# Moving the second trunk one head ahead and splitting the query chunks in a decoder block with expert retrieval

## The chip, the cores and the metric

The kernel runs on one core of one Trainium2 chip, in float32 throughout. The metric is device time in microseconds (us) of one launch. Beside the times there is one execution under the hardware profiler. The engines are PE (TensorE: matmuls; PEld is its loading of weights), DVE (VectorE), ACT (ScalarE), POOL (GpSimd, which issues the indirect DMAs here) and SP (SyncE, which issues the plain ones).

## What is computed

A decoder block on 512 tokens of width 1024. The residual stream goes through (1) a mixer of latent attention (8 heads) beside chunkwise retention (4 heads), (2) cross-attention to 256 memory tokens (4 heads) and (3) an expert layer; a norm stands ahead of each, and one at the end. The expert layer, cut from the reference:

```python
q = (t @ w_pq).reshape(T, PEER_HEADS, 2, PEER_DKEY // 2)          # 8 heads, two halves of 128
s = jnp.einsum('thpd,pkd->thpk', q, sub_keys)                     # 128 keys for each half
top_s, top_i = lax.top_k(s, PEER_TOPK)                            # 16 of each half
cand = top_s[:, :, 0, :, None] + top_s[:, :, 1, None, :]          # 16 x 16 pairs
best_s, best_c = lax.top_k(cand.reshape(T, PEER_HEADS, 256), PEER_TOPK)
expert = i1 * PEER_KEYS + i2                                      # 16 of 16384 experts a head
gate = jax.nn.softmax(best_s, axis=-1)
act = gelu(einsum('thkd,td->thk', u_experts[expert], t))
out = einsum('thk,thkd->td', gate * act, v_experts[expert])
```

## The kernel before, in words

The 512 tokens are four blocks of 128, in two groups (0, 1) and (2, 3). Each group goes through a *trunk* (input products, attention, retention, output product, cross-attention, its output product) and then a *key choice*. The expert layer counts 32 *heads*: number n = 8 x block + head. A head has 32 rows to fetch for each token, 16 of u and 16 of v; one fetch brings one row of 1024 floats for each of 128 tokens.

**Steps.** A head is 33 steps (HEAD_STEPS): 16 dots of a u row with the token (DVE, L1260), one step that makes the gelu on ScalarE (L936 to L939) and the product gate x gelu / sum on DVE (L1267), and 16 v rows. A v row is either added by DVE (L1275) or by PE as a product with a diagonal matrix (L529) that ScalarE builds (L946); PE_SHARE says how many of the 16 go to PE, 11 for heads 0 to 6 and 15 to 23, and 8 for the others. PE lags the plan by five steps (PE_LAG).

**The order is written out by hand.** Each engine runs one program in order. Places in the trunk and the key choice carry a call of `hook`; `step_plan` gives every place a range of steps in proportion to SHARES, so expert steps are woven into other work. Before the change the 16 heads of blocks 0 and 1 are spread from the first key choice of group 0 to the third place of the key choice of group 1; heads 16 to 23 (EARLY) over the rest of that key choice and the late places; heads 24 to 31 run in a plain loop. The key choice has 32 places, four for each of its eight heads, and the places of group 1's are numbers 54 to 85.

**The key choice.** For each head h PE makes a query chunk (`columns_product`, L607: two halves of 128 columns, 16 products of 128x256 in all, 32 records in the trace), ScalarE empties both halves from PSUM (L899), PE makes the scores of the two blocks (L828, tile `ps`), DVE picks the 16 best keys of each half (`choose_keys`, L1327 to L1335) and then the 16 best pairs (`choose_pairs`, L1340 to L1365). The last instruction of `choose_pairs` writes the expert numbers, and POOL may then fetch. ScalarE makes the gates from the best scores (`gates`, L965 and L966); DVE waits for that inside `choose_pairs` to invert their sum (L1363). For the second block of a group the pairs are chosen later: at eight places of the next trunk (LATE), or at eight late places at the end.

On PE the order of the key choice is: chunk h, scores of head h-1 for the first block, three places, scores for the second block, one place. On ScalarE: empty chunk h, one place, gates of head h-1, three places. On DVE: keys of the first block, a place, pairs with a place in between, a place, keys of the second block, a place.

**Fetching.** POOL walks through all 1024 rows in order (`gathers`, L1593). Each takes a *space* from a ring and waits until its last row has been used (`slot_free`). The ring has 17 spaces, and others for part of the time: two of h_sb up to row X_UNTIL (then x is loaded again, `reload_x`), six of the keys and values of the attention from row KV_FROM (when the last attention is done), four of the memory's keys and values from row XKV_FROM (when the last cross-attention is done). SP loads the weight chunks into a ring of three slots; a slot is free when the last product of its chunk is done.

Of the kernel before, what the change touches and what calls it, by code (L numbers as in the profile page):

```python
# [21 lines left out]
P = 128  # L22
# [8 lines left out]
GROUPS = ((0, 1), (2, 3))  # L31
# [14 lines left out]
X_UNTIL = 300  # L46
KV_FROM = 296
XKV_FROM = 500
# [10 lines left out]
FINAL_FROM = NBLK * PH - 2  # L59
LAG = 2  # L60
# [192 lines left out]
def step_plan():  # L253
# [11 lines left out]
    for g, blocks in enumerate(GROUPS):  # L265
        heads = PH * len(blocks)
        where = places[g][starts[g]:]
        if g + 1 < len(GROUPS):
            where = where + places[g + 1][:starts[g + 1]]
        else:  # L270
            heads = EARLY
        total = heads * HEAD_STEPS
        first = blocks[0] * PH * HEAD_STEPS
        whole, seen, done = sum(share for *_, share in where), 0.0, 0
        for gg, i, share in where:
            seen += share
            upto = round(total * seen / whole)
            plan[(gg, i)] = range(first + done, first + upto)
            done = upto
# [34 lines left out]
def build_trunk(nc, t, out, consts):  # L314
# [9 lines left out]
    with ExitStack() as ctx:  # L324
# [176 lines left out]
        def _(pe):  # L501
# [96 lines left out]
            def columns_product(g, kind, n, blocks, tag, src):  # L598
# [5 lines left out]
                for i in range(2):  # L604
# [4 lines left out]
                    ins.then_inc(tl.full[0], 1)  # L609
                release(g, kind, n, tl)  # L610
# [27 lines left out]
            for g, blocks in enumerate(GROUPS):  # L638
# [178 lines left out]
                for h in range(PH + 1):  # L817
                    if h < PH:
                        columns_product(g, "pq", h, blocks, ("pq", g), "f_t")
                        if h == 0:  # L820
                            hook(g)
                    if h >= 1:
                        for i in range(2):
                            pe.wait_ge(*tile(("pq", g), h - 1, i).free)
                        for j, b in enumerate(blocks):
                            tl = open_tile(("ps", h - 1, b))
                            for i in range(2):
                                ins = pe.matmul(tl.ap[:, i * KEYS:(i + 1) * KEYS],  # L828
                                                xq_t[:, (h - 1) % 2, i, j * P:(j + 1) * P], sk[:, i, :],
                                                start=True, stop=True)  # L830
                            ins.then_inc(tl.full[0], 1)
                            for _ in range(1 if j else 3):
                                hook(g)
# [56 lines left out]
        def _(act):  # L890
# [93 lines left out]
            for g, blocks in enumerate(GROUPS):  # L984
# [169 lines left out]
                for h in range(PH + 1):  # L1154
                    if h < PH:
                        for i in range(2):
                            tl = tile(("pq", g), h, i)
                            act.wait_ge(*tl.full)
                            empty(tl, xq_t[:, h % 2, i, 0:nb * P], tl.ap[:, 0:nb * P])
                        if h == 0:  # L1160
                            hook(g)
                    if h >= 1:
                        hook(g)
                        gates(h - 1, blocks[0])
                        for _ in range(nb + 1):
                            hook(g)
# [20 lines left out]
        def _(dve):  # L1187
# [66 lines left out]
            def expert_step(head, b, step):  # L1254
# [8 lines left out]
                elif step == TOPK:  # L1263
                    dve.wait_ge(gelu_ready, head + 1)
# [72 lines left out]
            def choose_pairs(h, b, slot, between=None):  # L1337
# [4 lines left out]
                pairs = cand.rearrange("p a b -> p (a b)")  # L1342
                link(nc.vector.max(best[:, 0:8], pairs))
# [4 lines left out]
                if between:  # L1348
# [13 lines left out]
                dve.wait_ge(soft_ready.sem, b * PH + h + 1)  # L1362
                link(nc.vector.reciprocal(gate_scale[:, b * PH + h:b * PH + h + 1],  # L1363
                                          gate_sum[:, b * PH + h:b * PH + h + 1]))
# [273 lines left out]
```

## Time and profile before

| | |
|---|---|
| median of 3 runs | 1874.5 us (1873.56 to 1874.55) |
| the profiled execution's own time | 1873.32 us |
| its span, first to last instruction | 1870.2 us |
| busy: PE, DVE, POOL, ACT | 1299.2, 1306.0, 1005.8, 400.4 us |
| granted clock of PE, mean | 0.846 |
| read from HBM | 619.88 MB, of it 537.99 MB by the expert rows' queue |

No engine is busy throughout, so the page's first part does not tell what bounds the kernel. The stages do: the span is cut where the work changes (first trunk alone, key choice, second trunk, key choice, late pairs, plain loop), and in each stage one looks at what the DMA engines moved and at which engine was never idle.

### The profile page before, as it was taken

How to read it: one execution, taken by the hardware profiler on the slowest of the kernel's cores; microseconds unless marked ns; L12 is line 12 of the kernel's file. 1: busy time of each engine (PE TensorE's matmuls, PEld its weight loads, DVE VectorE, ACT ScalarE, POOL GpSimd, SP SyncE). 2: the span in 40 equal slices, each digit the busy share in tenths (PEclk: the TensorE clock that was granted, in tenths of full speed). 3: DMA queues.
4: the chain of work that ended last, by engine and by line, in shares of the span. 5: the costliest groups of instructions: out<-in, count | busy, mean ns of one | idle time of the engine just before them, and what ended most of it. 6: DMA issues, size and time to landing. Idle time of an engine off the chain costs nothing.

```text
span 1870.2 us, 16659 instructions
## 1 busy us (share of the span) xinstructions
PE 1299.2 (69%) x4534; PEld 837.4 (45%) x4534; DVE 1306.0 (70%) x2774; ACT 400.4 (21%) x1029; POOL 1005.8 (54%) x1030
## 2 busy tenths in 40 slices
PE   7799899946667768798688897477565554454433
PEld 6588677824335334466455565243332222121111
DVE  1112312388888887777777777789779998977776
ACT  4422212211112423322213212112111121010201
POOL 0000000077654656766666774667767777777774
PEclk9799899978878878899899998797787777777777
DMA  6142332399987989999999999899989999999997
GB/s 210 51 145 104 119 113 70 134 376 420 384 290 264 347 339 362 419 389 413 420 421 420 420 420 404 334 378 419 419 339 380 403 404 401 410 420 420 420 420 305
DMA packets 166284, 623.10 MB, mean 333 GB/s; under 512 B 23216, under 2 KB 23472, under 8 KB 157232
## 3 DMA queue, kind: packets, MB, share of 16 engines
q0 software_dynamic: 147744, 537.99, 72.4%
q1 hardware_dynamic: 18448, 84.06, 11.9%
q8 instruction: 37, 0.61, 0.1%
q14 instruction: 55, 0.45, 0.1%
HBM read 619.88 MB, written 2.10 MB: 333 GB/s over the span
## 4 chain that ended last, share of the span: by engine, by line
PE 40%; DVE 40%; DMA 6%; issue 6%; POOL 4%; ACT 4%; POOLq 0%; DVEq 0%; ACTq 0%
DVE rows L1260 15%; PE psum L529 13%; PE psum L593 7%; PE psum L607 6%; PE psum L730 5%; DVE kv_space L1260 4%; DVE h_sb L1275 4%; DMA rows<-in_u_experts,expert 3%; POOL rows L1593 3%; PE psum L558 2%; PE psum L623 2%; DVE xkv_space L1260 2%; PE psum L632 1%; DVE psum L1275 1%; DMA kv_space<-in_v_experts,expert 1%
## 5 line engine op out<-in xcount | busy, mean ns | idle before, releaser
L1593 POOL DMA_INDIRECT rows<-in_u_experts,expert x371 | 374.8, 1010 | 568.9 <-DVE expert L1365 383.1
L529 PE MATMUL psum<-rows,diag 128*128 128x512 f32 x876 | 436.2, 648 | 243.1 <-ACT diag L946 191.9
L1260 DVE CUSTOM_DVE_ANT_0 rows<-rows,psum 128x1024 f32<-128x1024 f32 x371 | 434.1, 1218 | 12.9 <-DMA rows<-in_u_experts,expert 9.0
L1593 POOL DMA_INDIRECT rows<-in_v_experts,expert x371 | 352.0, 949 | 148.6 <-issue 85.7
L529 PEld LDWEIGHTS psum<-rows,diag 128*128 128x128 f32 x876 | 177.2, 209 | 474.8 <-issue 237.7
L607 PE MATMUL psum<-a_t,w_ring 128*128 128x256 f32 x768 | 175.5, 389 | 4.5 <-DVE a_t L1223 4.5
L607 PEld LDWEIGHTS psum<-a_t,w_ring 128*128 128x128 f32 x768 | 149.9, 196 | 29.9 <-issue 9.6
L529 PE MATMUL psum<-kv_space,diag 128*128 128x512 f32 x196 | 99.5, 655 | 75.5 <-ACT diag L946 51.9
L593 PE MATMUL psum<-w_ring,a_t 128*128 128x256 f32 (+1 forms) x704 | 150.5, 375 | 0.9 <-DVE a_t L1223 0.6
L1275 DVE SCALAR_TENSOR_TENSOR h_sb<-rows,pick_w,h_sb 128x1024 f32<-128x1024 f32 x110 | 141.3, 1285 | 4.7 <-DMA rows<-in_v_experts,expert 0.3
L593 PEld LDWEIGHTS psum<-w_ring,a_t 128*128 128x128 f32 x704 | 131.5, 192 | 21.3 <-issue 5.1
L1593 POOL DMA_INDIRECT kv_space<-in_u_experts,expert x89 | 91.2, 1024 | 56.0 <-DVE expert L1365 25.3
L730 PE MATMUL psum<-w_ring,a_t 128*128 128x256 f32 x512 | 115.2, 384 | 5.1 <-DMA w_ring<-in_w 5.1
L899 ACT ACTIVATE scratch<-psum 128x256 f32<-128x256 f32 (+3 forms) x80 | 36.5, 457 | 328.6 <-PE psum L607 200.3
L730 PEld LDWEIGHTS psum<-w_ring,a_t 128*128 128x128 f32 x512 | 97.6, 193 | 20.7 <-DMA w_ring<-in_w 6.1
L939 ACT ACTIVATE acts<-dots 128x16 f32<-128x16 f32 x32 | 6.9, 216 | 462.2 <-DVE dots L1260 462.0
L1260 DVE CUSTOM_DVE_ANT_0 kv_space<-kv_space,psum 128x1024 f32<-128x1024 f32 x89 | 104.7, 1218 | 1.6 <-DMA kv_space<-in_u_experts,expert 0.5
L946 ACT ACTIVATE diag<-cst,pick_w 128x128 f32<-128x128 f32 x304 | 96.7, 390 | 24.2 <-DVE pick_w L1267 19.7
L529 PE MATMUL psum<-xkv_space,diag 128*128 128x512 f32 x100 | 53.2, 675 | 66.5 <-ACT diag L946 44.1
L529 PEld LDWEIGHTS psum<-kv_space,diag 128*128 128x128 f32 x196 | 40.0, 211 | 129.0 <-ACT diag L946 76.5
L1593 POOL DMA_INDIRECT kv_space<-in_v_experts,expert x83 | 78.3, 944 | 25.3 <-issue 17.7
L1275 DVE SCALAR_TENSOR_TENSOR psum<-rows,pick_w,psum 128x1024 f32<-128x1024 f32 x42 | 54.2, 1290 | 29.0 <-DMA rows<-in_v_experts,expert 28.4
(166 smaller groups left out, 1594.0 us busy)
## 6 DMA issues: line engine op xcount, KB each, us to landing
w_ring<-in_w SPq DMA_DIRECT2D x70, 1024.0 KB, 7.6
rows<-in_u_experts,expert POOLq DMA_INDIRECT x371, 7.1
rows<-in_v_experts,expert POOLq DMA_INDIRECT x371, 8.2
w_ring<-in_w SPq DMA_DIRECT2D x4, 576.0 KB, 3.6
h_sb<-in_x SPq DMA_DIRECT2D x4, 512.0 KB, 5.9
out<-h_sb SPq DMA_DIRECT2D x4, 512.0 KB, 6.8
kv_space<-in_u_experts,expert POOLq DMA_INDIRECT x89, 9.8
kv_space<-in_v_experts,expert POOLq DMA_INDIRECT x83, 7.6
```

Of the source, the lines that this page charges most:

```text
L529: ins = pe.matmul(banks[SUM_BANK + i][:, :], diag[:, (turn_no - 1) % DIAGS, :], ring[s][:, i * 512:(i + 1) * 512], start=start, stop=stop)
L558: ins = pe.transpose(tl.ap[0:rows_out, i * P:(i + 1) * P], src(i), ident)
L593: ins = pe.matmul(tl.ap[:, 0:width], a_t[:, c, j * P:(j + 1) * P], w[:, c, 0:width], start=c == 0, stop=c == DC - 1)
L607: ins = pe.matmul(tl.ap[:, 0:len(blocks) * P], w[:, c, i * P:(i + 1) * P], a_t[:, c, 0:len(blocks) * P], start=c == 0, stop=c == DC - 1)
L623: ins = pe.matmul(tl.ap[:, 0:MEM], w[:, c, i * P:(i + 1) * P], mem_t[:, c, :], start=c == 0, stop=c == DC - 1)
L632: ins = pe.matmul(tl.ap[:, 0:CW], mem_t[:, c, m * P:(m + 1) * P], w[:, c, :], start=c == 0, stop=c == DC - 1)
L730: ins = pe.matmul(tl.ap[:, half * CW:(half + 1) * CW], a_t[:, c, j * P:(j + 1) * P], w[:, c, :], start=c == 0, stop=c == DC - 1)
L899: nc.scalar.activation(dst, src, ACT.Copy, scale=scale).then_inc(tl.free[0], 1)
L946: nc.scalar.activation(diag[:, (turn_no - 1) % DIAGS, :], ident, ACT.Copy, scale=pick_w[:, k:k + 1]).then_inc(diag_ready, 1)
L1260: nc.vector.tensor_tensor_reduce(out=ring[s], in0=ring[s], in1=t_psum, scale=1.0, scalar=0.0, op0=ALU.mult, op1=ALU.add, accum_out=dots[:, ...
L1275: nc.vector.scalar_tensor_tensor(sums, ring[s], pick_w[:, k:k + 1], sums, ALU.mult, ALU.add).then_inc(dve_used, 1)
L1593: nc.gpsimd.indirect_dma_start(ring[s], None, table[0], bass.IndirectOffsetOnAxis(ap=expert[:, head, k:k + 1], axis=0)).then_inc(row_in[s] ...
```

## The change

`step_plan` takes 33 steps (CARRY, one head) from the first stretch and gives them to the second: head 15 is no longer woven in up to the end of the second trunk, but follows it, ahead of head 16. Each trunk place therefore carries fewer expert steps, and each place after it more. The rows at which the ring's spaces come and go move with the trunk (X_UNTIL, KV_FROM, XKV_FROM). In the key choice, PE makes the scores of head h-1 for the first block ahead of chunk h, then a place, the first half of the chunk, a place, the second half, a place, the scores of the second block, a place; ScalarE empties one half ahead of the gates and the other a place later. The inversion of the gate sum moves from `choose_pairs` to the step that makes the product with the gelu, and `choose_pairs` waits, ahead of writing the best scores, for the gates of the head before it.

```diff
--- before.py
+++ after.py
@@ -43,9 +43,9 @@
 W_SLOTS = 3
 MEM_FIRST = 1 if len(GROUPS[0]) == 1 else 2
 ROWS = 17
-X_UNTIL = 300
-KV_FROM = 296
-XKV_FROM = 500
+X_UNTIL = 280
+KV_FROM = 281
+XKV_FROM = 472
 BANKS = 4
 TOKEN_BANK = 4
 SUM_BANK = 6
@@ -57,6 +57,7 @@
 PE_LAG = 5
 EARLY = 8
 FINAL_FROM = NBLK * PH - 2
+CARRY = 33
 LAG = 2
 SCRATCH = 1920
 EPS = 1e-6
@@ -269,8 +270,8 @@
             where = where + places[g + 1][:starts[g + 1]]
         else:
             heads = EARLY
-        total = heads * HEAD_STEPS
-        first = blocks[0] * PH * HEAD_STEPS
+        total = heads * HEAD_STEPS + (CARRY if g + 1 == len(GROUPS) else 0) - (CARRY if g + 2 == len(GROUPS) else 0)
+        first = blocks[0] * PH * HEAD_STEPS - (CARRY if g + 1 == len(GROUPS) else 0)
         whole, seen, done = sum(share for *_, share in where), 0.0, 0
         for gg, i, share in where:
             seen += share
@@ -595,7 +596,7 @@
                     ins.then_inc(tl.full[0], 1)
                 release(g, kind, n, tl)
 
-            def columns_product(g, kind, n, blocks, tag, src):
+            def columns_product(g, kind, n, blocks, tag, src, between=None):
 
                 w = weights(g, kind, n)
                 if n == 0:
@@ -607,6 +608,8 @@
                         ins = pe.matmul(tl.ap[:, 0:len(blocks) * P], w[:, c, i * P:(i + 1) * P],
                                         a_t[:, c, 0:len(blocks) * P], start=c == 0, stop=c == DC - 1)
                     ins.then_inc(tl.full[0], 1)
+                    if between and i == 0:
+                        between()
                 release(g, kind, n, tl)
 
             def memory_product(n):
@@ -815,22 +818,26 @@
                 left_operand("f_t", blocks, normed, lambda b: norm_no[("ffn", b)] + 1)
                 hook(g)
                 for h in range(PH + 1):
-                    if h < PH:
-                        columns_product(g, "pq", h, blocks, ("pq", g), "f_t")
-                        if h == 0:
+                    if h == 0:
+                        columns_product(g, "pq", 0, blocks, ("pq", g), "f_t")
+                        hook(g)
+                        continue
+                    for i in range(2):
+                        pe.wait_ge(*tile(("pq", g), h - 1, i).free)
+                    for j, b in enumerate(blocks):
+                        tl = open_tile(("ps", h - 1, b))
+                        for i in range(2):
+                            ins = pe.matmul(tl.ap[:, i * KEYS:(i + 1) * KEYS],
+                                            xq_t[:, (h - 1) % 2, i, j * P:(j + 1) * P], sk[:, i, :],
+                                            start=True, stop=True)
+                        ins.then_inc(tl.full[0], 1)
+                        hook(g)
+                        if j == 0:
+                            if h < PH:
+                                columns_product(g, "pq", h, blocks, ("pq", g), "f_t", lambda: hook(g))
+                            else:
+                                hook(g)
                             hook(g)
-                    if h >= 1:
-                        for i in range(2):
-                            pe.wait_ge(*tile(("pq", g), h - 1, i).free)
-                        for j, b in enumerate(blocks):
-                            tl = open_tile(("ps", h - 1, b))
-                            for i in range(2):
-                                ins = pe.matmul(tl.ap[:, i * KEYS:(i + 1) * KEYS],
-                                                xq_t[:, (h - 1) % 2, i, j * P:(j + 1) * P], sk[:, i, :],
-                                                start=True, stop=True)
-                            ins.then_inc(tl.full[0], 1)
-                            for _ in range(1 if j else 3):
-                                hook(g)
 
             for _ in range(PH * (len(GROUPS[-1]) - 1)):
                 hook(len(GROUPS) - 1)
@@ -1151,19 +1158,25 @@
                 if g + 1 < len(GROUPS):
                     mix_roots(GROUPS[g + 1])
                 hook(g)
-                for h in range(PH + 1):
+                def empty_queries(h, i):
+
+                    tl = tile(("pq", g), h, i)
+                    act.wait_ge(*tl.full)
+                    empty(tl, xq_t[:, h % 2, i, 0:nb * P], tl.ap[:, 0:nb * P])
+
+                for i in range(2):
+                    empty_queries(0, i)
+                hook(g)
+                for h in range(1, PH + 1):
+                    hook(g)
                     if h < PH:
-                        for i in range(2):
-                            tl = tile(("pq", g), h, i)
-                            act.wait_ge(*tl.full)
-                            empty(tl, xq_t[:, h % 2, i, 0:nb * P], tl.ap[:, 0:nb * P])
-                        if h == 0:
-                            hook(g)
-                    if h >= 1:
+                        empty_queries(h, 0)
+                    gates(h - 1, blocks[0])
+                    hook(g)
+                    if h < PH:
+                        empty_queries(h, 1)
+                    for _ in range(nb):
                         hook(g)
-                        gates(h - 1, blocks[0])
-                        for _ in range(nb + 1):
-                            hook(g)
             for _ in range(PH * (len(GROUPS[-1]) - 1)):
                 hook(len(GROUPS) - 1)
 
@@ -1261,6 +1274,8 @@
                                                    scalar=0.0, op0=ALU.mult, op1=ALU.add,
                                                    accum_out=dots[:, step:step + 1]).then_inc(dve_used, 1)
                 elif step == TOPK:
+                    dve.wait_ge(soft_ready.sem, head + 1)
+                    link(nc.vector.reciprocal(gate_scale[:, head:head + 1], gate_sum[:, head:head + 1]))
                     dve.wait_ge(gelu_ready, head + 1)
                     if head:
                         dve.wait_ge(diag_ready, pe_before(head))
@@ -1340,6 +1355,8 @@
                 link(nc.vector.tensor_tensor(cand, values[:, 0, :].unsqueeze(2).to_broadcast([P, TOPK, TOPK]),
                                              values[:, 1, :].unsqueeze(1).to_broadcast([P, TOPK, TOPK]), ALU.add))
                 pairs = cand.rearrange("p a b -> p (a b)")
+                if b * PH + h:
+                    dve.wait_ge(soft_ready.sem, b * PH + h)
                 link(nc.vector.max(best[:, 0:8], pairs))
                 link(nc.vector.max_index(best_c[:, 0:8], best[:, 0:8], pairs))
                 link(nc.vector.match_replace(pairs, best[:, 0:8], pairs, LOW))
@@ -1359,9 +1376,6 @@
                                              places_of[:, :, :].unsqueeze(2).to_broadcast([P, 2, TOPK, TOPK]),
                                              ALU.mult))
                 link(nc.vector.tensor_reduce(picked[:, :, :], hit[:, :, :, :], AX.X, ALU.add))
-                dve.wait_ge(soft_ready.sem, b * PH + h + 1)
-                link(nc.vector.reciprocal(gate_scale[:, b * PH + h:b * PH + h + 1],
-                                          gate_sum[:, b * PH + h:b * PH + h + 1]))
                 link(nc.vector.scalar_tensor_tensor(expert[:, b * PH + h, :], picked[:, 0, :], float(KEYS),
                                                     picked[:, 1, :], ALU.mult, ALU.add), expert_ready)
 
```

## Rows read from the trace of the kernel before

**Rows 1.** The page's first line.

```profile
span 1870.2 us, 16659 instructions
```

**Rows 2.** Busy time by stage: engines' us (instructions), granted PE clock, DMA share, GB/s.

```profile
376.00:592.00 216.00, 127.66 (x410) 78.27 (x411) 188.89 (x530) 36.48 (x101) 137.98 (x136) 0.79 0.92 358
592.00:760.00 168.00, 130.79 (x400) 71.07 (x399) 134.92 (x281) 58.34 (x149) 101.72 (x105) 0.86 0.91 343
760.00:1160.00 400.00, 335.74 (x1285) 233.44 (x1285) 307.15 (x527) 95.10 (x220) 269.86 (x274) 0.92 1.02 416
1160.00:1440.00 280.00, 177.22 (x520) 98.98 (x518) 232.51 (x602) 47.72 (x124) 187.87 (x192) 0.81 0.95 375
1440.00:1640.00 200.00, 98.86 (x199) 42.18 (x200) 189.45 (x343) 32.34 (x99) 150.66 (x155) 0.73 1.02 406
1640.00:1850.00 210.00, 93.88 (x174) 35.45 (x172) 157.78 (x214) 20.58 (x60) 157.46 (x167) 0.73 1.03 420
```

The engines stand in the order PE, PEld, DVE, ACT, POOL.

**Rows 3.** The same view of three stretches round head 16.

```profile
1160.00:1190.00 30.00, 26.38 (x75) 13.85 (x74) 17.75 (x55) 5.50 (x15) 12.38 (x13) 0.94 0.69 260
1190.00:1220.00 30.00, 6.19 (x22) 3.99 (x21) 29.04 (x67) 5.13 (x15) 18.37 (x20) 0.60 1.03 420
1220.00:1240.00 20.00, 20.00 (x69) 12.27 (x68) 13.18 (x42) 1.75 (x5) 14.87 (x15) 1.00 0.88 322
```

**Rows 4.** Waits of POOL, 1160 to 1440: us in total, times, longest.

```profile
POOL kv_space L1593 <- DVE expert L1365: 25.3, 1, 25.3
```

**Rows 5.** Waits of DVE: two from 376:592, the longest of 1160:1440 and of 760:1160.

```profile
DVE key_s L1327 <- PE psum L828: 13.3, 3, 5.6
...
DVE gate_scale L1363 <- ACT gate L966: 1.6, 1, 1.6
...
DVE key_s L1327 <- PE psum L828: 43.0, 7, 10.9
...
DVE h_sb L1249 <- PE psum L593: 22.1, 9, 3.7
```

**Rows 6.** Timeline of PE, ACT and DVE at the first key choice: start, us, what.

```profile
352.62 14.05 PE L607 MATMUL psum<-a_t,w_ring 128*128 128x256 f32 x64 [1.49 <-DVE a_t L1223]
...
359.86 0.38 ACT L899 ACTIVATE scratch<-psum 128x256 f32<-128x256 f32 x1 [3.07 <-PE psum L607]
...
367.22 0.50 DVE L1327 MAX8 key_s<-psum 128x8 f32<-128x128 f32 x2 [11.22 <-PE psum L828]
...
375.75 0.18 DVE L1365 SCALAR_TENSOR_TENSOR expert<-picked 128x16 uint32<-128x16 f32 x1
```

**Rows 7.** The page's costliest groups: busy us, mean ns, then idle time.

```profile
L1260 DVE CUSTOM_DVE_ANT_0 rows<-rows,psum 128x1024 f32<-128x1024 f32 x371 | 434.1, 1218 | 12.9 <-DMA rows<-in_u_experts,expert 9.0
```

**Rows 8.** Timeline of DVE: keys of one block, then pairs with one v row between.

```profile
466.60 0.50 DVE L1327 MAX8 key_s<-psum 128x8 f32<-128x128 f32 x2
...
469.50 1.28 DVE L1275 SCALAR_TENSOR_TENSOR h_sb<-rows,pick_w,h_sb 128x1024 f32<-128x1024 f32 x1
...
476.36 0.42 DVE L1340 TENSOR_TENSOR hit<-key_s 128x256 f32<-128x256 f32 x1
...
479.33 1.28 DVE L1275 SCALAR_TENSOR_TENSOR h_sb<-rows,pick_w,h_sb 128x1024 f32<-128x1024 f32 x1
...
483.31 0.17 DVE L1365 SCALAR_TENSOR_TENSOR expert<-picked 128x16 uint32<-128x16 f32 x1
```

**Rows 9.** Timeline of PE, DVE and POOL in the first key choice, 485 to 533.

```profile
485.18 5.32 PE L529 MATMUL psum<-rows,diag 128*128 128x512 f32 x12
...
518.09 3.78 PE L529 MATMUL psum<-rows,diag 128*128 128x512 f32 x4 [19.80 <-ACT diag L946]
521.67 7.77 PE L607 MATMUL psum<-a_t,w_ring 128*128 128x256 f32 x32
...
529.99 0.50 DVE L1327 MAX8 key_s<-psum 128x8 f32<-128x128 f32 x2 [5.56 <-PE psum L828]
...
532.41 0.94 POOL L1593 DMA_INDIRECT rows<-in_u_experts,expert  x1 [8.50 <-PE psum L529]
```

## The prediction

> **What bounds the kernel now.** I read the stages of the span first, then the stretch round the first block of the second group, then the waits, then single pieces of the timeline. The execution's span is 1870.2 us [rows 1]. In the table of stages [rows 2] the last column is the reading: while nothing starves the transfers they move 420 GB/s (1640 to 1850 us), and each expert row of 128 x 1024 x 4 bytes = 524,288 bytes then takes 1.25 us. 1024 such rows have to come in, so what the transfers lose earlier ends the kernel later. Loss of a stage = its length x (1 - rate / 420): 31.9 us in 376 to 592 (358 GB/s; the first group's key choice, called A here), 30.8 in 592 to 760 (343; start of the second trunk, B), 3.8 in 760 to 1160 (416; the rest of it, C), 30.0 in 1160 to 1440 (375; the second group's key choice, D), 6.7 in 1440 to 1640 (406; the late pairs, E). Together 103 us. DVE is busy 189 of 216 us in A and 233 of 280 in D: there it paces the order, and spaces come free at its pace.
>
> Inside D stands a hole of another kind [rows 3]: 1160 to 1190 runs at 260 GB/s, 1220 to 1240 at 322. That is 11.4 + 4.7 = 16.1 us. Its cause: POOL sat 25.3 us until DVE had written the expert numbers of head 16 [rows 4]. All rows of heads 0 to 15 were in and the next head was not chosen. POOL's 25.3 us are not the price, since rows in flight were still landing; the 16.1 us are.
>
> DVE's waits for key scores are 13.3 us in A and 43.0 in D, and in C its longest wait is for a product, with none for a row [rows 5].
>
> **The change, part by part.**
>
> *Scores ahead of the next query chunk, at the start.* PE runs two query chunks in one piece of 14.05 us before the first scores. DVE idles 11.22 us and begins at 367.22; the first expert numbers are written at 375.75 [rows 6]. The first chunk's second half left PSUM at 359.86 + 0.38 = 360.24 us, so scores moved ahead of the second chunk come about 0.7 us later, near 360.9. POOL waits for nothing else at that point: -6 us (ends -3, if ScalarE is late with that half, and -6.5).
>
> *Stage A.* The plan spreads 15 heads over the places that took 16: 495 / 528 of the steps, so 4.0 instead of 4.3 at each place of A and 9 fewer in all. A head with 11 rows on PE costs DVE 16 x 1.17 (434.1 us / 371 [rows 7]) + 5 x 1.28 [rows 8] = 25.1 us, or 0.78 us a step with its gelu product: 7 us. The pattern that makes DVE wait is plain at 518 us [rows 9]: after one pick PE takes a whole query chunk (7.77 us), DVE waits 5.56 us for scores behind it, and POOL 8.50 us for the space that PE's next pick would free. With scores first and half a chunk at a time both shrink. I take 10.5 of the 14.9 us of such waits as gone (13.3, and 1.6 at the gate sum [rows 5]). DVE's stage is 17.5 us shorter, and 9 rows x 1.25 = 11 us of transfers leave it: -6 us of loss (ends -11, all waits gone, and +4, none).
>
> *Stage B.* A quarter of a head leaves it: 8 rows, 10 us of transfers, 7 us of DVE. The choices of pairs there stay as they are (2.87 + 2.97 us from rows 8), less the wait at the gate sum. +2 us (ends -3, +8).
>
> *Stage C.* Half a head leaves: 20 us of transfers, but DVE's 14.5 us (16 x 1.17 + 8 x 1.28 = 29 a head) or PE's 7 us (8 picks x 1.77, half of it; 5.32 us for three picks [rows 9]). As DVE never waits for a row here, the order could fall behind the transfers by 5.5 to 13 us. The spaces cover part of it: the four of the memory keys come in 28 rows earlier, 4 x 1.25 = 5 us. +2 us (ends 0, +13).
>
> *The hole.* With head 15 behind the trunk, expert 16 is ready at place 55 of the second group, after step 14.28 instead of 15.28. Head 15 then still has rows to fetch: 29 spaces beyond row 14 x 32 + 28 reach row 24 of head 15, so 7 rows or 9 us are left even with every space filled, against 2.9 us for the rest of the pairs [rows 8]. Head 17 comes after step 15.19 instead of 16.17. -16 us (ends -8, if the hole moves to a later head, and -16).
>
> *Rest of D and E.* 30.0 + 6.7 - 16.1 = 20.6 us of loss are left. DVE's waits for scores are 43.0 us, of which the first, 3.6, is part of the hole; about 39 can go, while head 15 brings 25 us of DVE work and 40 us of transfers. DVE's share falls from pacing to about equal: a choice takes it 27.3 x 0.78 + 5.8 + 2 x 2.9 = 33 us, the transfers 27.3 x 32 / 33 x 1.25 + 2.5 for a chunk = 36. The late places get 12.4 steps instead of 11, where DVE needs 15.5 us and the rows 15. I take -10 us (ends -18, +5).
>
> *At nothing.* The reciprocal moves to a point where DVE waits for ScalarE's gelu anyway. The new wait ahead of the overwritten best scores is for a gate that ScalarE makes a whole choice earlier; without that cover it costs what the old one did, 1.6 us in A. SP's loads of query chunks now wait for the second half: three slots hold two more chunks, some 50 us of work. POOL's queue gets its two reloads of x 20 rows sooner and the spaces of keys and values 15 sooner; the trunk steps that free them come 16 to 28 steps sooner too, so POOL finds them free as before.
>
> Sum: -6 - 6 + 2 + 2 - 16 - 10 = -34 us. The profiled execution took 1873.3 us, 3.1 more than its span; 1839.3, and with the 1.2 us by which the median of the runs (1874.5) lies above it, 1840.
>
> **A rule that speaks against it.** From 1190 to 1220 us PE was busy 6.19 us and was granted 0.60 of its clock; in the 20 us after, busy throughout, 1.00 [rows 3]. After 19.80 us of idling one pick took 3.78 us [rows 9], against 1.77 in a run: 1.2 instead of 2.4 GHz. A chunk cut in halves with waiting steps between may so run its halves at the lower level. The Trainium skill, "TensorE: Matmul & The Clock Gate", section "HAM oscillation", says that bursts of matmuls broken by waits fall back to half rate each time; the rows here agree for a pick after a long idle stretch, and no row shows it for half a chunk. By that rule the time would be the second rival's.
>
> **The rivals.**
> 1. *The trunk does not follow.* C takes its time for the trunk's own products, and the missing half head shows as idle transfers: the +13 end instead of +2, and +2 more in B: 1853. For it: PE busy 336 of 400 us in C, DVE never out of rows. Against: the spaces that come sooner.
> 2. *Cold halves.* One half of each chunk, 3.5 us longer, in the 8 of 16 choices in which PE is behind with picks and DVE waits for it: 28 us back, 1868. For it: the 0.60; against: in A and D PE has picks on both sides of most halves.
> 3. *More goes.* All waits of DVE in A go (-11), B gains its 3 and D and E 18: 1820.
> 4. *Slower.* ScalarE now empties the second half between two groups of expert steps. Where PE is behind with picks (a head's 11 cost it 11 x 1.77 = 19.5 us, DVE's five 6.4), ScalarE stands at that half with the next gelu and diagonals behind it, and DVE waits at the product. It decides from 34 / 16 = 2.1 us a choice on; one half, 3.5 us, in each of 16 choices is 56 us: 1896. For it: ScalarE's strict order; against: PE's five-step lag and DVE's 15 us of own work between the two blocks' scores.
> 5. *It does nothing here.* POOL still waits for head 16, because spaces are filled further ahead than counted, and the waits only change places: 1873. The count of 9 us against 2.9 speaks against it.
>
> **How the numbers follow.** Forecast 0.50, rival 1 0.20, rival 2 0.07, rival 3 0.12, rival 4 0.07, rival 5 0.04. From 1815 to 1866 lie the forecast with its bounds, rival 1 and rival 3; the ends of the terms, not all on one side, make some 20 us round 1840. A measurement of this kernel can tell about 0.2%, 3.7 us, from no change. Faster 0.87 (forecast, rivals 1, 3 and most of 2), same 0.05, slower 0.08.
>
> **What would show it.** First expert numbers near 369.5 us; no wait of POOL for an expert number after the first; DVE's waits for scores under 15 us in all instead of 67; expert 16 near 1140 us; C still above 410 GB/s; 1160 to 1440 above 405. Wrong, if C falls to 400 or below (rival 1), the clock in A falls under its 0.79 and query halves take 7 us (rival 2), or DVE's waits for the gelu grow beyond some 2 us each (rival 4).

## The result, and the profile after

The changed kernel takes 1899.1 us (median of 4 runs, 1894.7 to 1902.8) where the kernel before takes 1874.0 beside it: a ratio of 1.0134 [1.0111, 1.0157], 25 us slower. The forecast was 1840. The profiled span is 1901.0 us (1870.2 in [rows 1]).

First the stages, as in [rows 2] (the columns after the window are its length, the busy us of PE, PEld, DVE, ACT and POOL, PE's granted clock, DMA share and GB/s):

```profile
376.00:592.00 216.00, 133.86 (x457) 86.05 (x456) 192.41 (x535) 37.42 (x105) 133.08 (x133) 0.80 0.92 353
592.00:760.00 168.00, 123.59 (x372) 65.72 (x371) 123.25 (x249) 59.99 (x149) 95.61 (x98) 0.80 0.87 326
760.00:1160.00 400.00, 322.51 (x1212) 225.18 (x1211) 280.65 (x497) 88.23 (x208) 254.10 (x259) 0.90 0.98 391
1160.00:1440.00 280.00, 177.36 (x532) 102.45 (x531) 238.21 (x594) 48.46 (x126) 193.64 (x194) 0.81 0.98 381
1440.00:1640.00 200.00, 110.01 (x228) 47.04 (x227) 186.90 (x349) 34.86 (x100) 153.63 (x153) 0.76 1.01 399
1640.00:1850.00 210.00, 93.15 (x176) 35.60 (x175) 157.07 (x218) 20.67 (x61) 158.74 (x169) 0.74 1.03 420
```

By the prediction's own formula, length x (1 - rate / 420), the losses are now 34.5, 37.6, 27.6, 26.0, 10.0 and 0: 135.7 us against 103. The largest part of the difference is in the third row, the rest of the second trunk (C): 27.6 against 3.8. D loses 4 us less, E 3 more.

POOL's one wait for an expert number after the start (us in total, times, longest):

```profile
POOL kv_space L1607 <- DVE expert L1379: 0.3, 1, 0.3
```

The 25.3 us of [rows 4] are gone, and with them the hole of [rows 3]: 1160 to 1190 now runs at 405 GB/s instead of 260. Yet the stage from 1160 to 1440 went only from 375 to 381 GB/s. DVE's waits over the whole span, first before the change, then after:

```profile
DVE key_s L1327 <- PE psum L828: 67.5, 11, 11.2
...
DVE pick_w L1267 <- ACT acts L939: 19.0, 28, 3.5
...
DVE h_sb L1300 <- PE psum L529: 8.7, 2, 5.5
```

```profile
DVE key_s L1342 <- PE psum L830: 42.6, 11, 11.5
...
DVE h_sb L1315 <- PE psum L530: 20.4, 3, 9.6
...
DVE pick_w L1282 <- DVE gate_scale L1278: 7.8, 24, 0.3
DVE pick_w L1282 <- issue: 6.0, 3, 3.0
...
DVE pick_w L1282 <- ACT acts L946: 3.1, 1, 3.1
```

Waits for key scores fell from 67.5 us to 42.6, not to under 15. The waits ahead of the product with the gelu (tile `pick_w`), on which the slower rival rested, are 16.9 us in 28 times, against 19.0 in 28 before; two of them pass 2 us, both in the second trunk, and in the key choices none is longer than 0.3. The waits for PE's sum of a block (L1315) grew from 8.7 to 20.4; more on them below. Last the timelines of the first key choice, DVE's and PE's (start, duration, and in brackets the idle time before it):

```profile
361.63 0.50 DVE L1342 MAX8 key_s<-psum 128x8 f32<-128x128 f32 x2 [6.80 <-PE psum L830]
369.95 0.17 DVE L1379 SCALAR_TENSOR_TENSOR expert<-picked 128x16 uint32<-128x16 f32 x1
...
423.95 3.62 PE L608 MATMUL psum<-a_t,w_ring 128*128 128x256 f32 x16
440.31 7.07 PE L608 MATMUL psum<-a_t,w_ring 128*128 128x256 f32 x32
```

The start moved as foretold: keys at 361.63 instead of 367.22, expert numbers at 369.95 instead of 375.75. Half a chunk (16 records) takes 3.62 us and a whole one 7.07, so these halves run at the rate of the whole; of 16 halves seen alone in the two key choices 13 took 3.62 us, the longest 4.74.

### The profile page after: what moved, and what is told of

Read it like the earlier page. It is cut to its first block and busy times, and to the rows that moved or that the text cites. A ratio compares the mean times of both kernels' runs of the same rounds, so it can differ in the third digit from the quotient of the medians.

```text
span 1901.0 us, 16660 instructions
## 1 busy us (share of the span) xinstructions
PE 1304.8 (69%) x4534; PEld 841.9 (44%) x4534; DVE 1304.0 (69%) x2774; ACT 401.7 (21%) x1030; POOL 1014.2 (53%) x1030
## 5 line engine op out<-in xcount | busy, mean ns | idle before, releaser
L1607 POOL DMA_INDIRECT rows<-in_u_experts,expert x381 | 386.0, 1013 | 588.7 <-DVE expert L1379 370.6
L1273 DVE CUSTOM_DVE_ANT_0 rows<-rows,psum 128x1024 f32<-128x1024 f32 x381 | 445.7, 1217 | 15.3 <-DMA rows<-in_u_experts,expert 11.2
L1607 POOL DMA_INDIRECT rows<-in_v_experts,expert x357 | 343.4, 962 | 131.2 <-issue 90.3
L608 PEld LDWEIGHTS psum<-a_t,w_ring 128*128 128x128 f32 x768 | 149.8, 196 | 38.4 <-issue 14.9
L530 PE MATMUL psum<-kv_space,diag 128*128 128x512 f32 x208 | 106.0, 653 | 75.4 <-ACT diag L953 52.1
L1290 DVE SCALAR_TENSOR_TENSOR h_sb<-rows,pick_w,h_sb 128x1024 f32<-128x1024 f32 x105 | 134.9, 1285 | 4.4
L1607 POOL DMA_INDIRECT kv_space<-in_v_experts,expert x94 | 89.8, 956 | 39.0 <-issue 19.2
L1607 POOL DMA_INDIRECT kv_space<-in_u_experts,expert x80 | 83.9, 1049 | 42.0 <-issue 22.5
L530 PEld LDWEIGHTS psum<-kv_space,diag 128*128 128x128 f32 x208 | 42.1, 209 | 128.1 <-ACT diag L953 76.7
L1273 DVE CUSTOM_DVE_ANT_0 kv_space<-kv_space,psum 128x1024 f32<-128x1024 f32 x80 | 94.2, 1217 | 2.5 <-DMA kv_space<-in_u_experts,expert 1.3
L1262 DVE TENSOR_TENSOR h_sb<-h_sb,psum 128x256 f32<-128x256 f32 x32 | 13.5, 420 | 84.0 <-PE psum L594 83.7
```

The costliest lines, as they stand in the source:

```text
L530: ins = pe.matmul(banks[SUM_BANK + i][:, :], diag[:, (turn_no - 1) % DIAGS, :], ring[s][:, i * 512:(i + 1) * 512], start=start, stop=stop)
L608: ins = pe.matmul(tl.ap[:, 0:len(blocks) * P], w[:, c, i * P:(i + 1) * P], a_t[:, c, 0:len(blocks) * P], start=c == 0, stop=c == DC - 1)
L1262: last_read(nc.vector.tensor_tensor(hb, hb, tl.ap[:, 0:CW], ALU.add), tl)
L1273: nc.vector.tensor_tensor_reduce(out=ring[s], in0=ring[s], in1=t_psum, scale=1.0, scalar=0.0, op0=ALU.mult, op1=ALU.add, accum_out=dots[:, ...
L1290: nc.vector.scalar_tensor_tensor(sums, ring[s], pick_w[:, k:k + 1], sums, ALU.mult, ALU.add).then_inc(dve_used, 1)
L1607: nc.gpsimd.indirect_dma_start(ring[s], None, table[0], bass.IndirectOffsetOnAxis(ap=expert[:, head, k:k + 1], axis=0)).then_inc(row_in[s] ...
```

## The experiments

All times stand beside runs of the kernel before on the same chip; ratios are to it, with a 95% interval. The DVE timeline of each run's profiled execution gives four lengths: **A** from the first keys to the expert numbers of head 9 (at the second trunk's second place), **trunk** from there to the first keys of the second group, **D** from there to the pairs of the last late head, **end** from there to the start of DVE's last instruction.

| run | us | ratio | A | trunk | D | end |
|---|---|---|---|---|---|---|
| before | 1874.0 | 1 | 235.2 | 558.0 | 387.9 | 317.5 |
| after | 1899.1 | 1.0134 [1.0111, 1.0157] | 224.8 | 574.8 | 408.6 | 326.8 |
| e1_carry_only | 1909.8 | 1.0196 [1.0167, 1.0224] | 228.9 | 569.9 | 409.0 | 324.8 |
| e2_no_carry | 1855.7 | 0.9901 [0.9882, 0.9921] | 228.4 | 559.5 | 376.9 | 319.6 |
| e3_scores_only | 1858.5 | 0.9911 [0.9895, 0.9928] | 236.4 | 554.1 | 379.0 | 320.0 |
| e4_recip_only | 1870.6 | 0.9982 [0.9971, 0.9992] | 232.4 | 559.8 | 386.2 | 317.1 |
| f2_carry_8 | 1887.3 | 1.0072 [1.0055, 1.0088] | 229.4 | 587.2 | 376.9 | 323.9 |
| f1_carry_17 | 1894.1 | 1.0105 [1.0088, 1.0122] | 229.1 | 576.4 | 399.4 | 320.9 |
| f4_carry_66 | 1896.8 | 1.0115 [1.0098, 1.0131] | 219.2 | 548.8 | 425.7 | 334.4 |
| f3_share_moved | 1895.9 | 1.0115 [1.0098, 1.0132] | 221.6 | 567.7 | 409.2 | 325.9 |
| g1_aligned_carry | 1864.7 | 0.9949 [0.9930, 0.9969] | 195.2 | 562.6 | 410.9 | 327.1 |
| g2_shift_8 | 1872.0 | 0.9988 [0.9977, 1.0000] | 224.9 | 571.0 | 389.4 | 319.0 |
| h2_shift_16 | 1894.5 | 1.0100 [1.0084, 1.0115] | 214.2 | 592.6 | 397.1 | 321.3 |
| h3_shift_24 | 1900.5 | 1.0136 [1.0121, 1.0152] | 200.9 | 604.8 | 403.6 | 321.2 |
| g3_one_piece | 1857.8 | 0.9921 [0.9900, 0.9942] | 231.9 | 559.6 | 374.0 | 323.6 |
| h1_wider_hole | 1864.6 | 0.9947 [0.9934, 0.9961] | 229.8 | 558.3 | 384.3 | 320.5 |
| h4_early_9 | 1868.9 | 0.9962 [0.9949, 0.9975] | 231.8 | 562.2 | 430.3 | 276.6 |
| i1_after_lag9 | 1866.4 | 0.9953 [0.9939, 0.9968] | 214.2 | 557.7 | 389.5 | 334.6 |
| i2_base_lag9 | 1847.8 | 0.9856 [0.9833, 0.9878] | 216.8 | 572.0 | 358.8 | 333.1 |
| i3_shift_24_lag9 | 1862.7 | 0.9941 [0.9920, 0.9961] | 200.5 | 572.0 | 389.2 | 331.6 |

**The parts.** e1 is the kernel before with the carry and the three ring rows alone; e2 the changed kernel without them; e3 the new order of PE and ScalarE alone; e4 the moved reciprocal alone.

```diff
# e1: into before, with the two lines of step_plan; e2: out of after, with CARRY = 0
+CARRY = 33
...
-X_UNTIL = 300
-KV_FROM = 296
-XKV_FROM = 500
+X_UNTIL = 280
+KV_FROM = 281
+XKV_FROM = 472
# e3: the hunks of PE's and ScalarE's key choice alone, into before
# e4: the reciprocal alone, into before
+                    dve.wait_ge(soft_ready.sem, head + 1)
+                    link(nc.vector.reciprocal(gate_scale[:, head:head + 1], gate_sum[:, head:head + 1]))
...
+                if b * PH + h:
+                    dve.wait_ge(soft_ready.sem, b * PH + h)
...
-                dve.wait_ge(soft_ready.sem, b * PH + h + 1)
-                link(nc.vector.reciprocal(gate_scale[:, b * PH + h:b * PH + h + 1],
-                                          gate_sum[:, b * PH + h:b * PH + h + 1]))
```

> The kernel before with the carried head and its three ring rows alone; the order of the key choice and the place of the reciprocal stay. Theory (the carry is what costs): the trunk, which in the changed kernel reached the first keys of the second group at the same time as before (1161 against 1160 us) with 33 steps fewer ahead of it, does so here too, and the time is 1890 us or more. Rival (the new order costs, ScalarE and DVE standing behind the second half): 1840 to 1865 us, since the hole of 16 us is filled and nothing else is touched.

> The changed kernel with the carry at 0 and the ring rows of before; scores first, halves and the moved reciprocal stay. Theory (the carry costs): 1855 to 1868 us, the 6 us at the first key choice and the 7 to 14 us that the changed kernel was ahead by its end. Rival (the new order costs): 1885 us or more.

> The kernel before with scores first and the chunk in halves alone (PE's and ScalarE's order), no carry, reciprocal where it was. Theory: within 4 us of the kernel without the carry, since the reciprocal is worth the 4.3 us of waits at most. If the moved reciprocal is what matters: 1872 us or more here.

> The kernel before with the gate sum inverted at the gelu product alone. Theory: within 4 us of 1874, as the waits of 1.6 and 2.7 us that it removes are small. Rival: it makes pairs wait for the gates of the head before, 1880 us or more.

The carry alone costs some 36 us, and 43 on top of the other two parts (1899.1 - 1855.7). The order of the scores gains 16, the reciprocal 3, which the prediction had at nothing. So two parts are gains and the third, on which most of the forecast rested, is a loss larger than both.

**Fewer or more steps carried.** The same change with 8, 17 and 66 steps, and the ring's rows moved in proportion:

```diff
-CARRY = 33
+CARRY = 8
```

> The changed kernel with a carry of 17 steps (half a head) and ring rows half way (290, 288, 486). Measured so far: 1856 us at 0, 1899 at 33. Theory (expert steps are free beside the trunk and cost DVE time in the key choice): the second trunk, from the first late pairs to the first keys of the second group, stays at 559 to 575 us, and the time is in between, 1872 to 1882 us. Rival (what counts is which part of a head falls on which place): the trunk's length leaves that band by 10 us or more either way, and the time with it.

> The changed kernel with a carry of 8 steps and ring rows in proportion (295, 292, 493). Theory: 1860 to 1870 us, 1.3 us a step over the kernel without carry, less what of the hole of 16 us it fills. Rival (part of a head on a place): outside of that. If the hole were worth its 16 us alone: below 1850.

> The changed kernel with a carry of 66 steps (two heads; ring rows 260, 266, 444). Theory (free steps): the trunk is not shorter than 550 us, the hole stays filled, and the 33 further steps cost their DVE time and more, 1930 to 1950 us. Rival (the trunk follows the number of steps, and 33 is an unlucky alignment): the trunk is shorter by 30 us or more than at 33, and the time is 1900 us or less.

The loss is not in proportion: the first 8 steps cost 32 us, the next 58 cost 10. All three ranges of the theory were missed. So was f1's rival, as its trunk left the band by 1 us and not by 10; f4's rival had the time, but a trunk 26 us shorter where it wanted 30. The more steps are carried, the shorter the trunk (587.2, 576.4, 574.8, 548.8 us for 8, 17, 33 and 66), but the step from none to 8 lengthens it by 28 at once. So something other than the number of steps is at work there.

**PE's share.** A carry lets the last head with 11 rows on PE run further into the trunk. f3 moves the table one head earlier:

```diff
-PE_SHARE = (11,11,11,11,11,11,11,8,8,8,8,8,8,8,8,11,11,11,11,11,11,11,11,11,8,8,8,8,8,8,8,8)
+PE_SHARE = (11,11,11,11,11,11,8,8,8,8,8,8,8,8,11,11,11,11,11,11,11,11,11,11,8,8,8,8,8,8,8,8)
```

> The changed kernel with the table of PE's rows moved by one head as well: head 6 has 8 rows on PE and head 14 has 11, so that the places of the second trunk meet heads with 8 as before. Rival (head 6 with 11 rows on PE, now later in the trunk, is what lengthened it from 733 us on): the trunk is 10 to 20 us shorter, 1880 to 1888 us. Theory (free steps): within 6 us of 1899.

The trunk is 7 us shorter, the time 3: a small part of the loss, not its main cause.

**Position within a head.** A carry also changes which of a head's 33 steps falls on which trunk place. These runs keep the number of steps at every trunk place and start them 8, 16 or 24 steps earlier, with no carry; the steps left over go to the last place of that stretch, the third of the second group's key choice. g1 is a carry of a whole head: all 33 steps are taken from the first key choice, each trunk place keeps its position within a head, and the table of PE's shares moves one head too.

```diff
+        if g + 1 < len(GROUPS):
+            own = [(g, i) for gg, i, _ in where if gg == g]
+            less = plan[own[-1]].stop - MOVE
+            for n, at in enumerate(own):
+                plan[at] = range(first + less * n // len(own), first + less * (n + 1) // len(own))
+            rest = [(gg, i) for gg, i, _ in where if gg != g]
+            for at in rest:
+                plan[at] = range(plan[at].start - MOVE, plan[at].stop - MOVE)
+            if MOVE_BACK:
+                plan[rest[-1]] = range(plan[rest[-1]].start, first + total)
```

> The kernel without carry, with the number of steps of every place of the second trunk unchanged, but all of them 8 steps earlier in the order (the first key choice takes 8 fewer, the last place of that plan 8 more; ring rows 292, 288, 492). Nothing is carried. Theory (position within a head decides): the trunk, 559.5 us without carry, is 10 us or more longer, and the time 1868 us or more against 1856. Rival (the carry, not the position): within 5 us of both.

> As the shift by 8 steps without carry, but 16 (ring rows 284, 280, 484). Theory (position within a head): the trunk, 559.5 us at 0, 571.0 at 8, about 562 at a whole head, is 568 us or more. If the trunk only minds where the shift by 8 happened to put one step: below 564.

> The same with 24 steps (ring rows 276, 272, 476). Theory: 565 us or more in the trunk, coming back towards the 562 of a whole head.

> The changed kernel with the carried head taken whole from the first key choice: its places take 91 steps instead of 124, and every place of the second trunk has exactly the steps of the plan without carry, one head earlier (PE's table one entry earlier, ring rows 268, 264, 468). So the carry is there, and the position within a head at every trunk place is that of the kernel before. Theory (position within a head decides): from the expert numbers of head 9 to the first keys of the second group 559 us plus or minus 6, as without carry (559.5), where the changed kernel took 574.9; the time 1855 to 1872 us. Rival (the carry or its ring rows lengthen the trunk): 572 us or more, and 1885 us or more.

With one and the same number of steps at every place the trunk takes 559.5, 571.0, 592.6 and 604.8 us at a shift of 0, 8, 16 and 24, and 562.6 at a whole head. (24 was expected to come back towards 562 and did the opposite.) So position is worth up to 45 us. The shift runs leave PE's table where it is and move the ring's rows along; f3 puts the table at 7 us of trunk, and g1 moves the rows further without loss there, so neither can make up the 45. And g1, a carry that keeps the position, costs 9 us over e2 where the changed kernel costs 43. The windows over each trunk, and over D behind it, for e2:

```profile
589.60:1149.10 559.50, 461.12 (x1631) 296.51 (x1630) 434.53 (x794) 153.21 (x369) 369.52 (x375) 0.89 0.99 395
1149.10:1526.00 376.90, 238.36 (x664) 128.39 (x663) 334.42 (x807) 69.76 (x188) 272.18 (x273) 0.81 0.99 396
```

for the trunk of h3:

```profile
564.00:1168.80 604.80, 453.32 (x1588) 296.09 (x1588) 426.43 (x778) 151.92 (x367) 367.86 (x377) 0.84 0.93 366
```

and for the changed kernel:

```profile
586.40:1161.20 574.80, 452.89 (x1607) 295.00 (x1606) 410.37 (x758) 148.77 (x360) 354.04 (x360) 0.87 0.94 370
1161.20:1569.80 408.60, 252.47 (x690) 134.68 (x689) 361.87 (x849) 75.73 (x199) 292.97 (x290) 0.80 0.99 385
```

No engine is busy longer in h3's trunk than in e2's: all of the 45 us are idle time. The changed kernel has 24 us less of DVE work in its trunk than e2 and takes 15 us longer. Step by step along DVE's own trunk instructions the lost time lies in several places, not in one, and in other places for each shift: h3 is 14 us behind e2 when e2's trunk is 57 us old, 23 at 150 and 42 at 421; h2 is level at 134 and 30 behind at 241.

The same table gives the price of a step outside the trunk. A gives up and D takes the shifted steps: A is 3.5, 14.2, 27.5 and 33.2 us shorter for 8, 16, 24 and 33 steps, D 12.5, 20.2, 26.7 and 34.0 longer. Over a whole head both come to about 1 us a step, a little more than DVE's own work for it: in the windows above, D has 27.5 us more DVE work in the changed kernel than in e2 and takes 31.7 longer.

**Is it PE's lag?** PE takes a row's step five steps behind the plan. Its queue is strictly in order, so a pick whose diagonal is not yet built holds up the trunk's products behind it. The last three runs give it nine steps: the changed kernel, e2, and h3, the worst position.

```diff
-PE_LAG = 5
+PE_LAG = 9
```

> The changed kernel with PE nine steps behind the plan instead of five. Theory (the trunk's loss at a displaced position is a coupling of a few steps: PE stands at a diagonal or a product of the trunk while its picks hold spaces, so that the spread over many places depends on where in a head each falls): more slack takes a good part of it away, 1870 to 1890 us, the trunk 555 to 567 instead of 574.8. Rival (more lag only holds spaces longer, and the loss comes from the plan's own sums, DVE's dots meeting DVE-heavy places): 1895 to 1915, the trunk 573 or longer.

> The same nine steps of lag on the version without the carry (1855.7 us, trunk 559.5). Theory: little to gain where the position already fits, 1850 to 1862 us. Rival: spaces held four steps longer cost it as much as they do the changed kernel, 1862 to 1880 us.

> The same nine steps of lag on the version without the carry whose trunk steps come 24 earlier (1900.5 us, trunk 604.8, the worst position). Theory: it gains most of the three, 1865 to 1885 us, the trunk under 590. Rival: no gain, 1895 to 1915 us, the trunk 600 or longer.

The two positions that took 559.5 and 604.8 us now both take 572.0. So the difference between these two came through the short lag; shifts of 8 and 16 were not run with nine steps. The changed kernel gains 33 us, h3 38, e2 8, as the theory had it, each a little beyond its range. PE's waits for a diagonal in the trunk, for the changed kernel and the same with nine steps:

```profile
PE psum L530 <- ACT diag L953: 39.4, 8, 8.7
```

```profile
PE psum L530 <- ACT diag L953: 8.5, 2, 5.2
```

They shrink in e2 and h3 as well (27.5 to 10.8, 27.5 to 2.3). As e2 and h3 have the same 27.5 us at five steps, this sum does not by itself tell a good position from a bad one; which of the waits does is left open, and so is why a carry of 8, whose trunk is shifted by 2 to 8 steps, took longer (587.2) than a shift of 8 throughout (571.0).

With nine steps the carry still costs 18.6 us (1866.4 against 1847.8). The windows over trunk and D, for i1:

```profile
577.10:1134.90 557.80, 451.22 (x1615) 299.27 (x1614) 411.51 (x759) 149.85 (x361) 347.35 (x357) 0.88 0.94 372
1134.90:1524.40 389.50, 246.83 (x675) 130.26 (x675) 362.00 (x848) 75.22 (x198) 290.17 (x287) 0.81 1.02 409
```

and for i2:

```profile
579.20:1151.20 572.00, 465.76 (x1652) 302.76 (x1651) 435.27 (x794) 153.51 (x369) 373.72 (x379) 0.88 0.97 390
1151.20:1510.00 358.80, 235.22 (x652) 125.47 (x651) 334.56 (x807) 69.78 (x188) 260.85 (x262) 0.82 1.00 400
```

Here the trunk does follow: 23.8 us less of DVE work, 14.2 us less time. But D has 27.4 us more and takes 30.7 longer, since DVE is busy there 93% of the time either way. Work was moved from a stage that gives back 0.6 of it to one that charges all of it.

D also has a wait for which the prediction had no term. Where a block's last head ends, DVE adds the sums that PE made of its v rows (L1315), and PE must be done with them. With a carry the end of head 15 lies deeper in D, and DVE stands there 9.6 us in the changed kernel (at 1228 us), 9.0 in i1 and 5.7 to 13.0 in the other carries; no run without a carry waits at that head. What this wait costs is not shown: in i1 DVE's waits for scores in D are shorter by 5.5 us in turn (5.9 against 11.4 in i2).

**What the hole was worth.** h1 takes e2 and makes it wider: ahead of the rows of head 16 POOL also waits until DVE is done with the scores of the same query head for the last block. h4 takes e2 and moves head 24 out of the plain loop into D.

```diff
# h1, in POOL's loop over the heads, ahead of gathers(head)
+                if head == GROUPS[-1][0] * PH:
+                    pool.wait_ge(*tile("ps", 0, GROUPS[-1][1]).free)
# h4
-EARLY = 8
+EARLY = 9
```

> The kernel without carry (1856 us) with the hole made wider on purpose: POOL also waits, ahead of the first row of head 16, until DVE has read the scores of the second block, 15 us after the expert numbers. DVE's first dot of that head comes 19 us after the expert numbers. Theory (DVE paces the key choice, so a hole in the transfers costs only what DVE waits for rows): the first rows land about 5 us after DVE wants them, 3 to 8 us more, 1859 to 1864 us. Rival (transfers lost here are lost for good, which is how the hole was priced at 16 us): 13 to 17 us more, 1869 us or above.

> The kernel without carry with nine heads instead of eight woven into the second group's key choice and late pairs: the 33 steps that a carry adds there, taken from the plain loop at the end, and the trunk untouched. Theory (DVE paces that stretch): from the first keys of the second group to the last pairs 377 us become 400 to 410; the plain loop, where a head takes 40 us of transfers, gives back up to 40, so the time is 1845 to 1858 us. Rival (33 more steps there ride free beside the transfers): the stretch stays within 8 us of 377, and the time is 1835 us or less.

POOL's wait grew by 16.2 us, from 19.4 to 35.6, and the time by 8.9: just past the theory's range, and well short of the rival's 13 to 17. DVE's waits for a row in h1, over 1149 to 1526 us:

```profile
DVE rows L1273 <- DMA rows<-in_u_experts,expert: 7.7, 3, 3.6
...
DVE kv_space L1273 <- DMA kv_space<-in_u_experts,expert: 2.5, 1, 2.5
```

These 10.2 us are about what the wider hole costs. In e2, with a hole much as before, DVE has no such wait at the first row of head 16. Its timeline there:

```profile
1161.40 0.18 DVE L1379 SCALAR_TENSOR_TENSOR expert<-picked 128x16 uint32<-128x16 f32 x1
1162.41 1.30 POOL L1607 DMA_INDIRECT kv_space<-in_u_experts,expert  x1 [19.40 <-DVE expert L1379]
...
1174.90 0.50 DVE L1342 MAX8 key_s<-psum 128x8 f32<-128x128 f32 x2 [12.00 <-PE psum L830]
...
1180.57 1.22 DVE L1273 CUSTOM_DVE_ANT_0 kv_space<-kv_space,psum 128x1024 f32<-128x1024 f32 x1
```

The first row is asked for at 1162.41 and used at 1180.57, with no wait in brackets: DVE came 18 us later anyway, after a wait of 12 us for scores. h4, with one head more in D, makes D 53.4 us longer for an end that is 43.0 shorter, which neither theory nor rival expected. D has 31.9 us more DVE work there (366.3 against 334.4), 11.5 more of waits for scores (42.1 against 30.6) and a wait of 9.2 for PE's sums at the end of head 23.

**Chunks whole.** g3 is e2 with the scores first and each chunk in one piece, the place behind it.

```diff
-                                columns_product(g, "pq", h, blocks, ("pq", g), "f_t", lambda: hook(g))
+                                columns_product(g, "pq", h, blocks, ("pq", g), "f_t")
+                                hook(g)
```

> The kernel without carry (1856 us), scores first, but the query chunk in one piece ahead of the place that stood between its halves. If the halves matter: 1862 us or more. If scores first is all of it: within 3 us of 1856.

2 us slower with intervals that overlap: the halves neither cost nor gain. What is left for the gain of e3 is the scores' place, with ScalarE's order to match.

## Why the prediction failed, step by step

- **The start**: right. -6 us foretold; keys 5.6 earlier, expert numbers 5.8.
- **Stage A**: -6 of loss foretold, +2.6 measured. The step "I take 10.5 of the 14.9 us of such waits as gone" failed: of 13.3 us of waits for scores in A 11.1 are still there. With nine steps of lag most of such waits do go (12.7 us in the whole span of i1, against 42.6), and with the chunk whole they stay as they are (48.6 in g3, 50.1 in e2): this points to PE's picks ahead of the scores rather than to the chunk.
- **Stages B and C**: +2 each foretold, with ends of +8 and +13; +6.8 and +23.8 measured. This is the step that decided. It assumed that the trunk follows its steps, short of what the transfers can cover. Instead the trunk grew by 16.8 us with 24 us less of DVE work than e2 has there, because the change also moved each place to another position within a head, a term that the sum left out. The runs show this at a constant number of steps, and that it counts at PE's lag of five steps: with nine the changed kernel's trunk takes 557.7. Rival 1 named the stage and the sign (C at 400 GB/s or below; it is 391), but its price of 1853 held only idle transfers.
- **The hole**: -16 foretold. POOL's wait went from 25.3 us to 0.3, so the carry does fill the hole, and the price was wrong: a hole in the transfers was counted as time though DVE waited for no row behind it. D then ran at the pace of DVE, busy for 361.9 of its 408.6 us. Two details missed: expert 16 came at 1174.9 us, not near 1140, since the trunk had not become shorter, and the spaces are 27 (17, 6 and 4), not 29. The hole closed with more to spare than counted all the same: POOL then still had 15 rows of head 15 to ask for, not 7.
- **The rest of D and E**: -10 foretold (ends -18, +5). With the hole D and E were to give 26 us; they gave back 0.7 of loss, and D on the DVE timeline is 20.7 us longer. The step "head 15 brings 25 us of DVE work" was right in size (27.5), but 39 us of waits were to make room for it, and only some 19 went (43.0 to 24.3 in [rows 5]'s stage).
- **At nothing**: the reciprocal gains 3 us; the new waits at the gates are as small as said (0.6 us, once). POOL did not find its spaces free as before: its waits behind PE's picks are 123.4 us (92.4 before, 77.3 in e2), the longest 21.4 in the trunk at 714 us. In h3 they are 88.2, so this sum does not tell a good position from a bad one either.
- **Rival 2**, cold halves: the clock in A is 0.80 (0.79 before), halves take 3.62 us. The Trainium skill, "TensorE: Matmul & The Clock Gate", section "HAM oscillation", has bursts broken by waits fall back to half rate; here 13 of 16 halves ran at the rate of a whole chunk, and g3, without halves, was no faster.
- **Rival 3**: by its own terms its sum is 1822, not 1820.
- **Rival 4**, slower through ScalarE: its 1896 is near the result by luck, as its mechanism is not there. The waits at the product did not grow (16.9 us against 19.0), and e2 and e3, which have the split chunks, are faster than before.

The fastest version run is the change without its carry and with a lag of nine, i2: 1847.8 us, 0.9856 [0.9833, 0.9878] of before.

## What to carry to other kernels

Price moved work twice, where it leaves and where it arrives, each by what the pacing engine does there: here a step gave back about 0.6 of its DVE time in the trunk and cost all of it in the key choice. Where steps are woven by hand into other work, a shift by part of a period is a change of its own, with a price that no count of steps shows; shift by whole periods, or give the in-order engine more slack first. A hole in the transfers was worth here only the time that its consumer waited for the data behind it.

## What was not expected

Schedules with the same number of expert steps at each trunk place took a trunk of 559.5 to 604.8 us by the position within a head, and the best and the worst position took the same 572.0 us as soon as PE ran nine steps behind in place of five. A lag of nine made the trunk of e2 12.5 us longer and its end 13.5, yet A 11.6 and D 18.1 shorter, so neither of these two lags is the better one in every stage.
